# Delta rule's inverse: per-chunk 64-by-64 blocks in place of 128-by-128 block-diagonal matrices

## What was changed

The matrices `m_t`, `inv`, `inv_t`, `x_m`, `b_m` are stored without their zero quarters: partitions 0 to 63 hold the block of a tile's first chunk, 64 to 127 that of its second, in 64 columns. A product of a tile and head becomes two of 64 by 64, one on the array's first rows and columns, one on its last; `chunk_products` alternates between them, each writing the PSUM bank of another tile, and makes both tiles in one group with one signal. A level so has three groups (level 5 two) where it had six (four), and each copy or subtraction covers both tiles at once with as many elements as one tile had. The transpose of `level1` becomes a product with a stacked identity, which is made at the start together with narrow masks. `wu` is cut into 64-row products as well.

```diff
-SPOTS_OF = {"l2": 2, "level1": 2, "wu": 2, "rot": 2}
+SPOTS_OF = {"l2": 2, "wu": 2, "rot": 2}
...
-        n = 0 if step[0] in NO_SPOT else (6 if step[1] < 5 else 4) if step[0] == "level" else SPOTS_OF.get(step[0], 1)
+        n = 0 if step[0] in NO_SPOT else (3 if step[1] < 5 else 2) if step[0] == "level" else SPOTS_OF.get(step[0], 1)
...
-            def sixteen(banks, t, lhs, rhs, turned=False):
-                for e in range(2):
-                    for p in range(PAIRS):
-                        mm = pe.matmul(banks[:, e, p * P:p * P + P], lhs[:, t, e, p, :],
-                                       rhs if turned else rhs[:, t, e, p, :], start=True, stop=True,
-                                       is_transpose=turned)
+            def chunk_products(banks, lhs, rhs):
+
+                for n in range(2):
+                    for e in range(2):
+                        for p in range(PAIRS):
+                            for k in range(2):
+                                t, rows_ = (n + k) % 2, slice(CHUNK * k, CHUNK * k + CHUNK)
+                                col = (PAIRS * e + p) * CHUNK
+                                mm = pe.matmul(banks[rows_, t, col:col + CHUNK], lhs[rows_, t, e, p, :],
+                                               stacked[rows_, :] if rhs is None else rhs[rows_, t, e, p, :],
+                                               start=True, stop=True)
                 mm.then_inc(spot_ready.handle, 1)
...
-                for t in range(TT):
-                    sixteen(free_spot(c, ("level1", 0), t), t, inv_t, ident, turned=True)
+                chunk_products(free_spot(c, ("level1", 0)), inv_t, None)
...
-                for t in range(TT):
-
-                    taken_spot(c, before, t if s == 1 else 2 + 2 * t)
-                    sixteen(free_spot(c, ("level", s), t), t, b_m, inv)
-                for t in range(TT):
-                    if s < 5:
-                        taken_spot(c, ("level", s), t)
-                        if s > 1:
-                            taken_spot(c, before, 3 + 2 * t)
-                        sixteen(free_spot(c, ("level", s), 2 + 2 * t), t, inv_t, x_m)
-                        sixteen(free_spot(c, ("level", s), 3 + 2 * t), t, x_m, inv_t)
-                    else:
-                        taken_spot(c, ("level", s), t)
-                        taken_spot(c, before, 3 + 2 * t)
-                        sixteen(free_spot(c, ("level", s), 2 + t), t, x_m, inv_t)
+                if s == 1:
+                    taken_spot(c, ("level1", 0), 0)
+                else:
+                    taken_spot(c, ("level", s - 1), 1)
+                chunk_products(free_spot(c, ("level", s), 0), b_m, inv)
+                taken_spot(c, ("level", s), 0)
+                if s > 1:
+                    taken_spot(c, ("level", s - 1), 2)
+                if s < 5:
+                    chunk_products(free_spot(c, ("level", s), 1), inv_t, x_m)
+                    chunk_products(free_spot(c, ("level", s), 2), x_m, inv_t)
+                else:
+                    chunk_products(free_spot(c, ("level", s), 1), x_m, inv_t)
...
-                for p, t, e in ((p, t, e) for p in range(PAIRS) for t in range(TT) for e in range(2)):
-                        h = 2 * p + e
-                        mm = pe.matmul(banks[HD * e:HD * e + HD, p // 2, p % 2 * T + t * P:p % 2 * T + t * P + P],
-                                       kbe[:, t, h * HD:h * HD + HD], inv_t[:, t, e, p, :], start=True, stop=True)
+                for p in range(PAIRS):
+                    for t in range(TT):
+                        for e in range(2):
+                            for k in range(2):
+                                rows_, at = slice(CHUNK * k, CHUNK * k + CHUNK), (TT * p + t) * CHUNK
+                                col = (2 * p + e) * HD
+                                mm = pe.matmul(banks[HD * e:HD * e + HD, k, at:at + CHUNK], kbe[rows_, t, col:col + HD],
+                                               inv_t[rows_, t, e, p, :], start=True, stop=True)
                 mm.then_inc(spot_ready.handle, 1)
...
-                for h in range(H):
-                    for t in range(TT):
-                        mm = pe.matmul(banks[:, t, h * HD:h * HD + HD], inv_t[:, t, h % 2, h // 2, :],
-                                       vb[:, t, h * HD:h * HD + HD], start=True, stop=True)
+                for n in range(2):
+                    for h in range(H):
+                        for k in range(2):
+                            t, rows_ = (n + k) % 2, slice(CHUNK * k, CHUNK * k + CHUNK)
+                            mm = pe.matmul(banks[rows_, t, h * HD:h * HD + HD], inv_t[rows_, t, h % 2, h // 2, :],
+                                           vb[rows_, t, h * HD:h * HD + HD], start=True, stop=True)
                 mm.then_inc(spot_ready.handle, 1)
...
-            def copy_mats(c, step, i, dst, t):
+            def copy_chunks(c, step, i, dst):
                 banks, free = wait_spot(c, step, i)
-                activate(dst[:, t].rearrange("p e q c -> p e (q c)"), banks, ACT.Copy).then_inc(free, 1)
+                activate(dst.rearrange("p t e q c -> p t (e q c)"), banks, ACT.Copy).then_inc(free, 1)
```

More of the change, by code:

```diff
@@ L255 @@
 C_PAIR = C_LEVEL + 6 * P
+C_STACK = C_LEVEL + 6 * CHUNK
 C_FREQ = C_PAIR + PAIRS * P
@@ L346, in mats, with chunks @@
             return tiles.rearrange("p a (b c) -> p (a b) c", c=P).rearrange("p (t e q) c -> p t e q c", t=TT, e=2)
-        m_t, inv, k_beta = mats(hT[:, 0:8, :]), mats(hT[:, 8:16, :]), hT[:, 16:20, :]
-        x_m, inv_t, b_m = mats(sq[:, :, :]), mats(qk_f[:, :, :]), mats(qk_m[:, :, :])
+        def chunks(tiles):
+            return tiles.rearrange("p a (b c) -> p (a b) c", c=CHUNK).rearrange("p (t e q) c -> p t e q c", t=TT, e=2)
+        m_t, inv, k_beta = chunks(hT[:, 0:4, :]), chunks(hT[:, 8:12, :]), hT[:, 16:20, :]
+        decays, x_m = mats(sq[:, :, :]), chunks(sq[:, 0:4, :])
+        inv_t, b_m = chunks(qk_f[:, 0:4, :]), chunks(qk_m[:, 0:4, :])
         qk_t = probs[:, 0:2048].rearrange("p (t e q c) -> p t e q c", t=TT, e=2, q=PAIRS)
@@ L399, in build @@
         rot = cst[:, C_ROT:C_ROT + P]
+        stacked = cst[:, C_STACK:C_STACK + CHUNK]
         w_bank, v_bank = spot[:, 4, 0:T], spot[:, 5, 0:T]
@@ L1132, in level @@
             def level(c, s):
-                before = ("level1", 0) if s == 1 else ("level", s - 1)
                 pe.wait_ge(*level_made.at(c, s + 1))
-                for t in range(TT):
-                    taken_spot(c, before, t if s == 1 else 2 + 2 * t)
-                    sixteen(free_spot(c, ("level", s), t), t, b_m, inv)
-                for t in range(TT):
-                    if s < 5:
-                        taken_spot(c, ("level", s), t)
-                        if s > 1:
-                            taken_spot(c, before, 3 + 2 * t)
-                        sixteen(free_spot(c, ("level", s), 2 + 2 * t), t, inv_t, x_m)
-                        sixteen(free_spot(c, ("level", s), 3 + 2 * t), t, x_m, inv_t)
-                    else:
-                        taken_spot(c, ("level", s), t)
-                        taken_spot(c, before, 3 + 2 * t)
-                        sixteen(free_spot(c, ("level", s), 2 + t), t, x_m, inv_t)
+                if s == 1:
+                    taken_spot(c, ("level1", 0), 0)
+                else:
+                    taken_spot(c, ("level", s - 1), 1)
@@ L1152, in wu @@
+                chunk_products(free_spot(c, ("level", s), 0), b_m, inv)
[7 more added lines that the diff above has]
+                    chunk_products(free_spot(c, ("level", s), 1), x_m, inv_t)
             def wu(c):
-                taken_spot(c, ("level", 5), 2)
@@ L1155, in wu @@
-                taken_spot(c, ("level", 5), 3)
+                taken_spot(c, ("level", 5), 1)
                 banks = free_spot(c, ("wu", 0), 0)
-                for p, t, e in ((p, t, e) for p in range(PAIRS) for t in range(TT) for e in range(2)):
-                        h = 2 * p + e
-                        mm = pe.matmul(banks[HD * e:HD * e + HD, p // 2, p % 2 * T + t * P:p % 2 * T + t * P + P],
-                                       kbe[:, t, h * HD:h * HD + HD], inv_t[:, t, e, p, :], start=True, stop=True)
+                for p in range(PAIRS):
[6 more added lines that the diff above has]
+                                               inv_t[rows_, t, e, p, :], start=True, stop=True)
@@ L1699, in decay @@
                 banks, free = wait_spot(c, ("pairs", t))
-                activate(x_m[:, t].rearrange("p e q c -> p e (q c)"), banks, ACT.Exp).then_inc(free, 1)
-            def copy_mats(c, step, i, dst, t):
+                activate(decays[:, t].rearrange("p e q c -> p e (q c)"), banks, ACT.Exp).then_inc(free, 1)
+            def copy_chunks(c, step, i, dst):
                 banks, free = wait_spot(c, step, i)
-                activate(dst[:, t].rearrange("p e q c -> p e (q c)"), banks, ACT.Copy).then_inc(free, 1)
```

(56 more changed lines are left out.)

## What the kernel has to compute

```python
m = jnp.where(strict, jnp.einsum('bnhid,bnhjd->bnhij', k_beta, k) * decay_mat, 0.0)
eye = jnp.eye(DN_CHUNK, dtype=jnp.float32)          # DN_CHUNK = 64
t_inv = lax.linalg.triangular_solve(eye + m, jnp.broadcast_to(eye, m.shape),
                                    left_side=True, lower=True, unit_diagonal=True)
w = t_inv @ (k_beta * jnp.exp(gc)[..., None])
u = t_inv @ v_beta
```

## Where the time went without the edit

| | |
|---|---|
| time before (median of 3 runs) | 2679.25 us (2678.88 to 2680.85) |
| span of the profiled execution | 2678.7 us |
| TensorE busy, matmuls | 2644.4 us (99%) |
| TensorE busy, weight loads | 2410.5 us (90%) |
| VectorE busy | 1447.5 us (54%) |
| ScalarE busy | 540.5 us (20%) |
| chain that ended last | PE 95%, VectorE 2%, ScalarE 1%, DMA 1% |
| of it, the products of the inverse (L1119) | 4% |

### Profiler output for the unedited kernel

The page is one execution under the profiler, slowest core; times in us unless marked ns, Lnnn a source line. Parts: engine busy times, 40 slices in busy tenths (PEclk is TensorE's granted clock), DMA queues, the critical chain, the costliest instruction groups (busy, mean ns, idle before and its releaser), DMA issues.

```text
span 2678.7 us, 48873 instructions
## 1 busy us (share of the span) xinstructions
PE 2644.4 (99%) x20846; PEld 2410.5 (90%) x20846; DVE 1447.5 (54%) x2416; ACT 540.5 (20%) x1133; POOL 7.3 (0%) x17
## 2 busy tenths in 40 slices
PE   8999999999999999999999999999999999999999
PEld 8999778989999999877988999969997699967999
DVE  6674254324766776334531567436773466625665
ACT  2111132111111111123211111142113421134110
POOL 0000000000000000000000000000000000000000
PEclk9999999999999999999999999999999999999999
DMA  6664231135556466422124655523444144441443
GB/s 262 222 228 172 109 110 48 48 139 193 220 213 224 183 219 226 166 87 79 48 71 160 247 201 202 210 97 132 163 179 147 70 155 161 163 152 64 145 171 111
DMA packets 52520, 414.84 MB, mean 155 GB/s; under 512 B 4080, under 2 KB 6384, under 8 KB 32080
## 3 DMA queue, kind: packets, MB, share of 16 engines
q1 hardware_dynamic: 48256, 357.96, 36.4%
q10 hardware_dynamic: 3456, 50.33, 5.1%
q0 software_dynamic: 592, 3.41, 0.3%
HBM read 410.64 MB, written 1.05 MB: 154 GB/s over the span
## 4 chain that ended last, share of the span: by engine, by line
PE 95%; DVE 2%; ACT 1%; DMA 1%; DVEq 0%; issue 0%; SPq 0%; ACTq 0%
PE units L813 30%; PE spots L813 23%; PE units L738 14%; PE units L934 7%; PE spots L1119 4%; PE units L1231 2%; PE spots L794 2%; PE units L1278 2%; PE units L1396 1%; PE units L912 1%; PE units L905 1%; DMA context_keys<-cond 1%; PE spots L1327 1%; PE spots L1308 1%; PE spots L1317 1%; ACT probabilities L1465 1%
## 5 line engine op out<-in xcount | busy, mean ns | idle before, releaser
L813 PE MATMUL units<-normed,weights 128*128 128x128 f32 x2176 | 270.5, 278 | 13.7 <-DMA weights<-stream 8.7
L813 PEld LDWEIGHTS units<-normed,weights 128*128 128x128 f32 x2176 | 257.3, 194 | 17.3 <-issue 16.9
L813 PE MATMUL spots<-normed,weights 128*128 128x128 f32 x2176 | 266.8, 276 | 0.2
L813 PEld LDWEIGHTS spots<-normed,weights 128*128 128x128 f32 x2176 | 255.5, 193 | 0.6 <-ACT normed L1465 0.3
L738 PE MATMUL units<-normed,weights 128*128 128x256 f32 x1040 | 230.7, 382 | 2.2 <-ACT normed L1465 2.2
L738 PEld LDWEIGHTS units<-normed,weights 128*128 128x128 f32 x1040 | 197.8, 191 | 32.6 <-issue 5.9
L1465 ACT ACTIVATE mla_q_rope<-units 128x256 f32<-128x256 f32 (+1 forms) x248 | 95.4, 387 | 528.6 <-PE units L813 487.3
L2088 DVE TENSOR_TENSOR delta_new_values<-spots,mla_q_rope 128x256 f32<-128x256 f32 x116 | 49.3, 425 | 267.1 <-PE spots L813 267.1
L934 PE MATMUL units<-normed,weights 128*128 128x256 f32 x832 | 191.1, 383 | 0.0
L813 PE MATMUL units<-hidden,weights 128*128 128x128 f32 x1472 | 180.9, 276 | 0.0
L813 PE MATMUL spots<-hidden,weights 128*128 128x128 f32 x1472 | 180.1, 275 | 0.0
(11 more groups left out here) (369 smaller groups left out, 3690.9 us busy)
## 6 DMA issues: line engine op xcount, KB each, us to landing
weights<-stream SPq DMA_DIRECT2D x138, 2048.0 KB, 7.8
weights<-stream SPq DMA_DIRECT2D x48, 1024.0 KB, 5.2
values_mla_qk_mla_values<-stream ACTq DMA_DIRECT2D x24, 2048.0 KB, 7.9
weights<-stream SPq DMA_DIRECT2D x16, 768.0 KB, 7.2
constants<-consts SPq DMA_DIRECT2D x1, 1094.5 KB, 16.7
residual<-x_in SPq DMA_DIRECT2D x1, 1024.0 KB, 4.9
weights<-stream SPq DMA_DIRECT2D x4, 256.0 KB, 5.2
conv_in<-ctx_in POOLq DMA_DIRECT2D x1, 1024.0 KB, 9.5
```

What stands on the lines that cost most here:

```text
L813: mm = pe.matmul(dst[:, m * P:m * P + P], weights[:, m, kt, :], moving(kt), start=(first and m == 0 and kt == 0), stop=(kt == n - 1), skip ...
```

## Measured

Run time went down by 1.3%.

The kernel after takes 2643.91 us (median of 4 runs, 2643.46 to 2645.5); the ratio to before is 0.9867, interval 0.9853 to 0.9881.

What follows compares the result with a forecast made beforehand. TensorE was taken to bound the kernel. Savings of 2.0 us in each of levels 1 to 4, 0.9 in level 5 and 0.9 for w and u, less 0.7, gave about 9 us per layer, 18 for two: 2661 us, range 2641 to 2674.

Steps and rivals of the forecast that it cites:

- TensorE's stream is what counts: Whole kernel: TensorE, busy 99% of the span, sets the end; the change is worth what leaves its stream, less added waits.
- The halved work of VectorE and ScalarE: At the inverse: the prediction said VectorE's work halves, but the fills hide it already; it did not mention ScalarE's.
- The new wait: Each inverse level: the 1.02 us copy after the first product has nothing to fill it; 1.4 us with drain and signal.
- The price of a pass: Inverse products: 38 ns for each of 64 small passes, from the scan's group; 2.44 us a product, where it was 3.57.
- The transposes made into products: First transposes, in `level1`: one pass each before, they become ordinary products; 0.7 us lost.
- w and u: The two products after the inverse: from 2.0 and 3.8 us to 2.44 each, 0.9 us saved.
- The way to a slower kernel that the prediction named: Opposite quarters don't overlap, 56 ns a pass: products stay 3.57 us, about 10 us per layer added, 2700 us; slower had 0.10.

## Afterwards

### Why the prediction was right in direction and short by half

The prediction was 2661 us, 18 less than before; the measured time is 2643.91, 36 less. The main cause of the gain is that two passes on opposite quarters of TensorE's array (64 of its rows by 64 of its columns) run at once. A product of both tiles is 64 small passes, two to each float32 product, in place of 32 full ones, and takes 1.91 us in place of 3.57. With the same products ordered so that neighbours share a quarter, a group took 3.70 us at the full clock, against 2.01 with alternation, and the kernel was slower than before, 2759.85 us, in part by a lower clock. The multiplications themselves overlap, not only a weight load with a multiplication beside it: the fill's passes of 256 moving columns take 3.46 us / 16 = 216 ns each, so 64 columns take about 54 ns by estimate, and with two quarters alternating a pass costs 30 ns, with all four 15.

Point by point:

- That TensorE's stream is what counts was right. The stage of the inverse, up to the scan, went from 81.93 to 64.07 us in the first layer and from 81.71 to 64.07 in the second, 35.5 us in all, while the rest of the spans differs by 1.3. The halved work of VectorE and ScalarE is no cause: in the one-quarter order, which lost, it is the same, 19.2 and 12.5 us busy in the stage.
- The new wait (both tiles in one group leave TensorE nothing to do while ScalarE copies the level's first product) was estimated at 1.4 us for each level, and was right: from a level's first product to its second are 1.30 us more than a product takes, and TensorE stands idle for 1.12 of it.
- The price of a pass was wrong, and with it the size. The step that failed was to divide the 0.61 us of a short group, the scan's 64-column products, by its 16 passes, "38 ns each", and to carry that to groups of 64. Part of the 0.61 is fixed: with the group made four times as long it took 2.01 us, so a further pass costs 29 ns and about 0.14 us belongs to the group. The trace of before could have hinted at it: the old product for w, 32 passes of twice the moving columns on the same two column halves, took 1.90 us from its start to the next product's. Counted as 64 passes of 64 columns (an assumption), that and the 0.61 for 16 give (1.90 - 0.61) / 48 = 27 ns a pass, by estimate.
- What this is worth: a product was to take 2.44 us and takes about 1.94 (1.91 and 1.97), in 14 products of a layer 7.0 us. The transposes made into products were to take 2.44 and take 2.01, 0.4. The five waits are 0.1 shorter each than estimated, 0.5.
- For w and u, forecast at 2.44 each, a second thing was missed: w's passes go round all four quarters, and it takes 0.99 us; u, on two, takes 1.97. That is 1.9 us a layer; but their old prices were durations, 2.0 and 3.8, where from start to start they took 1.90 and 3.62, so the miss is 1.6. With w ordered so that only two quarters alternate it took about 1.7 us.
- Against it stands what was left out: a dense product that a small one follows takes 3.65 us, in place of 3.46 for a fill before. Of the stage's seven, five lose 0.19 or 0.20 and the last two 0.10 and 0.05, 1.1 together. In sum the forecast missed 7.0 + 0.4 + 0.5 + 1.6 - 1.1 = 8.4 us a layer: 9 were forecast, 17.9 and 17.6 measured.
- The way to a slower kernel that the prediction named, no overlap and 56 ns a pass, is what the one-quarter order showed (58 ns at the full clock). For the total it gave 2700 us, where the run took 2759.85: TensorE's granted clock fell as well. Without that the run would have come to about 2696, by estimate: the lost overlap is 26 us a layer, and the lower clock the other 33.

### What to carry to other kernels

A block-diagonal product spends half of its passes' columns on zeros; stored by block and issued so that neighbouring products stand on different quarters of the array, it takes about half the time here, and a pass in a group that goes round all four costs a quarter of what it costs on one alone (15 and 58 ns). The order decides, not the size: the same small products, sorted by quarter, made the kernel slower than before. And a price read from a short group holds the group's fixed part (here about 0.14 us of 0.61): take the difference of two groups of different lengths, and put the fixed part aside.

### What the runs showed of the hardware that was not expected

- The granted clock of TensorE fell after a pause of only 1.11 us. In the kernel that used one quarter at a time, two groups with a dense product between them ran at 1.00; after 3.76 us of one-quarter passes and the pause for the copy the clock was 0.50 (1.2 GHz). It stayed there through the level's other two groups, 12.74 us, and part of the dense fill behind them (0.62 over it), and was 1.00 again in the next group. In two later levels it fell while TensorE was busy again, about 0.5 and 1.0 us into the group after the pause. With opposite quarters alternating, the same idle time of 1.12 us came in every level, and the clock was 1.00 throughout. So the pause alone does not bring it down; what in the one-quarter order does is not shown. Fills took 5.0 to 6.2 us there in place of 3.65.
- Four quarters in flight at 15 ns a pass. The Trainium skill, TensorEngine Tiling (Array Packing), says in its section Tiling Modes that the array can be four independent 64-by-64 tiles, and under Key Properties that different tiles load weights and multiply in parallel. The traces agree, with 58, 29 and 15 ns a pass for one, two and four.
- One PSUM bank for both quarters cost nothing: 1.91 us a product either way. The Trainium skill, TensorEngine Tiling (Array Packing), under Gotcha 1: PSUM Pressure, has it that different row tiles can't access one bank at the same time. For opposite quarters, which also differ in the partitions they write, no such cost shows, and the measurement decides. Row tiles on the same columns were not tried in one bank: w, on four quarters, keeps them in two.
- A group of small products that follows full-size ones starts with 0.33 us in which no weights are loaded, as in the row at 462.98. The Trainium skill, TensorEngine Tiling (Array Packing), says under Key Properties that changing the tiling mode drains TensorE. The gap fits that, but no run here isolates it, and on the way back, from small products to the fill at 459.33, no such gap shows.
